# An expert layer streamed as whole row blocks in two column chunks, through a ring of 18 pieces

**Trace summary.** The page is one execution under the profiler, slowest core; times in us unless marked ns, Lnnn a source line. Parts: engine busy times, 40 slices in busy tenths (PEclk is TensorE's granted clock), DMA queues, the critical chain, the costliest instruction groups (busy, mean ns, idle before and its releaser), DMA issues.

```text
span 1331.4 us, 21131 instructions
## 1 busy us (share of the span) xinstructions
PE 1253.5 (94%) x8477; PEld 675.0 (51%) x8477; DVE 327.4 (25%) x577; ACT 274.4 (21%) x496; POOL 40.2 (3%) x74
## 2 busy tenths in 40 slices
PE   5999999998997999998899999999989999999994
PEld 4887888886975344342344444434323444443321
DVE  3686555538664000110010011001001001100102
ACT  3475444436541000100000010000000001000101
POOL 2200000003100000000000000000000000000000
PEclk9999999999997999999899999999979999999997
DMA  8527555543384999999999999999999999999993
GB/s 296 178 64 253 202 184 186 184 169 101 136 312 167 350 348 380 394 394 394 394 394 394 393 393 387 352 392 394 394 393 394 393 393 394 382 352 388 393 394 153
DMA packets 189954, 419.74 MB, mean 315 GB/s; under 512 B 12256, under 2 KB 35056, under 8 KB 189856
## 3 DMA queue, kind: packets, MB, share of 16 engines
q1 hardware_dynamic: 187744, 412.07, 83.2%
q0 software_dynamic: 2112, 6.33, 1.5%
HBM read 417.30 MB, written 1.05 MB: 314 GB/s over the span
## 4 chain that ended last, share of the span: by engine, by line
PE 82%; DMA 6%; SPq 6%; ACT 3%; DVE 2%; issue 1%; DVEq 0%; ACTq 0%
PE bank L1864 25%; PE bank L1895 12%; PE bank L1844 9%; PE bank L1478 8%; PE bank L1482 7%; PE bank L1481 7%; PE bank L1879 5%; SPq L567 4%; DMA ring<-in_w_down_e 3%; PE bank L1801 2%; PE bank L1825 2%; DMA ring<-in_w_up_e 2%; SPq L576 1%; DMA raw<-in_w_in 1%; PE bank L1907 1%
## 5 line engine op out<-in xcount | busy, mean ns | idle before, releaser
L1864 PE MATMUL bank<-ring,xT 128*64 128x512 f32 x1792 | 401.4, 600 | 3.3 <-DMA ring<-in_w_up_e 3.2
L1864 PEld LDWEIGHTS bank<-ring,xT 128*64 128x64 f32 x1792 | 124.2, 138 | 255.0 <-issue 246.8
L1895 PE MATMUL bank<-ring,aT_turned 128*64 128x512 f32 x896 | 203.1, 593 | 6.2 <-DMA ring<-in_w_down_e 6.2
L1389 DVE TENSOR_TENSOR acts_main<-sg_main,bank 128x256 f32<-128x256 f32 x56 | 23.6, 422 | 501.6 <-ACT sg_main L956 501.6
L1844 PE MATMUL bank<-ring,xT 128*32 128x256 f32 x2240 | 133.9, 390 | 8.0 <-DMA ring<-in_w_up_e 8.0
L1895 PEld LDWEIGHTS bank<-ring,aT_turned 128*64 128x64 f32 x896 | 63.8, 137 | 136.2 <-issue 128.1
L956 ACT ACTIVATE sg_main<-bank 128x256 f32<-128x256 f32 x56 | 21.5, 384 | 466.4 <-PE bank L1864 466.4
L1844 PEld LDWEIGHTS bank<-ring,xT 128*32 128x32 f32 x2240 | 69.5, 111 | 65.0 <-issue 13.0
L1879 PE MATMUL bank<-ring,aT_turned 128*32 128x256 f32 x1120 | 69.1, 387 | 7.6 <-DMA ring<-in_w_down_e 5.9
L1478 PE MATMUL bank<-hi,eT_hi 128*128 128x512 f32 x176 | 70.4, 400 | 1.7 <-DVE eT_lo L1245 1.7
L1482 PE MATMUL bank<-hi,eT_lo 128*128 128x512 f32 x176 | 68.8, 391 | 0.0
(11 more groups left out here) (231 smaller groups left out, 1310.4 us busy)
## 6 DMA issues: line engine op xcount, KB each, us to landing
ring<-in_w_gate_e SPq DMA_DIRECT2D x224, 512.0 KB, 10.4
ring<-in_w_up_e SPq DMA_DIRECT2D x224, 512.0 KB, 11.5
ring<-in_w_down_e SPq DMA_DIRECT2D x224, 512.0 KB, 10.6
raw<-in_w_gate_d SPq DMA_DIRECT2D x11, 1024.0 KB, 5.2
raw<-in_w_up_d SPq DMA_DIRECT2D x11, 1024.0 KB, 7.8
raw<-in_w_down_d SPq DMA_DIRECT2D x11, 1024.0 KB, 8.0
raw<-in_w_out SPq DMA_DIRECT2D x8, 1024.0 KB, 4.8
raw<-in_w_in SPq DMA_DIRECT2D x8, 960.0 KB, 10.3
```

The costliest lines, as they stand in the source:

```text
L1864: last = mm(A_MAIN[j * MAIN:(j + 1) * MAIN, :].rearrange("p (a n) -> p a n", a=2), xt[:, k, 0:MAIN], pair[:, :, j * GROW:(j + 1) * GROW], ...
L1895: last = mm(D_MAIN[j * MAIN:(j + 1) * MAIN, :], aT_turned[:, (k % 2) * P + (k // 2) * MAIN:(k % 2) * P + (k // 2 + 1) * MAIN], ring[s][:, ...
```

**Starting point.**

| | before |
|---|---|
| time, median of 3 runs | 1329.07 us (1328.12 to 1330.23) |
| profiled execution, its own time | 1333.19 us |
| span of the profile | 1331.4 us |
| mean granted TensorE clock | 0.976 |
| TensorE (PE) busy | 1253.5 us, 94% |
| VectorE (DVE) / ScalarE (ACT) busy | 327.4 us / 274.4 us |
| moved by the transfer engines | 419.74 MB, mean 315 GB/s |
| chain that ended last | PE 82%, DMA 6%, SyncE queue 6%, ACT 3%, DVE 2% |

**Reference program.**

```python
D_MODEL = 1024; SEQ = 256; N_EXPERTS = 8; TOP_K = 2; D_FF = 2816; D_FF_EXPERT = 3584

def swiglu(h, w_gate, w_up, w_down):
    return (jax.nn.silu(h @ w_gate) * (h @ w_up)) @ w_down

def moe_swiglu(h, w_router, w_gate, w_up, w_down):
    logits = jnp.einsum('bsd,de->bse', h, w_router).astype(jnp.float32)
    top_val, top_idx = lax.top_k(logits, TOP_K)
    gates = jax.nn.softmax(top_val, axis=-1)
    combine = jnp.sum(jax.nn.one_hot(top_idx, N_EXPERTS, dtype=jnp.float32) * gates[..., None],
                      axis=-2).astype(h.dtype)
    out = jnp.zeros_like(h)
    for e in range(N_EXPERTS):
        out = out + combine[..., e:e + 1] * swiglu(h, w_gate[e], w_up[e], w_down[e])
    return out

def reference(x, ...):
    for l in range(DEPTH):                      # DEPTH = 2
        h = rms_norm(x, attn_pre_g[l])
        ...                                     # attention and pooling heads, projected to mix
        x = x + rms_norm(mix, attn_post_g[l])
        h = rms_norm(x, ffn_pre_g[l])
        f = swiglu(h, ...) if l % 2 == 0 else moe_swiglu(h, ...)
        x = x + rms_norm(f, ffn_post_g[l])
    return x
```

**Change tried.** The expert's hidden width is cut into two chunks (2048 and 1536 columns). Within a chunk all of gate is multiplied and then all of up. A gate or up piece is one block of 128 rows, 8 or 6 KB per partition; a down piece is two row blocks, as before, but moved by one transfer instead of two. The ring has 18 slots, in whatever order the pieces come. Gate and up products have their own sets of PSUM banks, and the transposed activations go back into the up banks. The extra slots are done for four pieces and then the main slots for the same four, and so on. The gather for the next expert and the scatter for the one before stand between pieces of up. The buffers of the sort and the activations move to other addresses.

```diff
-EC = 512
-ECN = D_FFE // EC
+CHUNKS = (2048, 1536)
+ECN = len(CHUNKS)
+DOWN = tuple(f // (2 * P) for f in CHUNKS)
+VISIT = ECN * 2 * KD + sum(DOWN)
-RING_E = (0, 1, 6, 7, 12, 13, 15, 16, 14, 2, 8, 3, 9, 4)
+RING_E = (0, 1, 6, 7, 12, 13, 15, 16, 14, 2, 8, 3, 9, 4, 10, 5, 11, 17)
...
-    A_MAIN, A_EXTRA, D_MAIN, D_EXTRA, B_TURN, B_PG = bank[0], bank[1], bank[4], bank[5], bank[2], bank[3]
-    B_PAIR = (bank[6], bank[7])
+    G_MAIN, G_EXTRA, U_MAIN, U_EXTRA = (bank[0], bank[1]), bank[2], (bank[3], bank[4]), bank[5]
+    D_MAIN, D_EXTRA = bank[6], bank[7]
+    B_PAIR, B_PG = G_MAIN, G_EXTRA
...
             def ring_free(x, q):
-                if not isinstance(x, int) or q >= NRING:
+                if q >= NRING:
                     wait_used(sp, x, q - NRING)
...
-                elif q >= 8:
+                elif 8 <= q < 14:
                     sp.wait_ge(piece_used, base + (9, 9, 10, 10, 11, 11)[q - 8])
+                elif q == 14:
+                    wait_full(sp, 1, "o11")
...
+            def load_rows(x, e, kind, c):
+                src = {"gate": w_gate_e, "up": w_up_e}[kind]
+                a, n = sum(CHUNKS[0:c]), CHUNKS[c]
+                for k in range(KD):
+                    q = piece_no(x, kind, c, k)
+                    ring_free(x, q)
+                    s = slot_of(x, q)
+                    sp.dma_start(ring[s][:, 0:n], src[0, ts(e, 1), k * P:(k + 1) * P, a:a + n].rearrange("a p n -> p (a n)"))\
+                        .then_inc(weights_loaded[s], 16)
...
+                load_rows(visit, e_now, "gate", 0)
+                if visit:
+                    load_down(visit - 1, e_last, 1)
+                load_rows(visit, e_now, "up", 0)
+                load_rows(visit, e_now, "gate", 1)
+                load_down(visit, e_now, 0)
+                load_rows(visit, e_now, "up", 1)
+            load_down(EXPERTS - 1, e_now, 1)
...
+            def project(x, kind, c, ks):
+                xt = xT[x % 2 if isinstance(x, int) else 0]
+                main, extra = (G_MAIN, G_EXTRA) if kind == "gate" else (U_MAIN, U_EXTRA)
+                w = CHUNKS[c] // 4
+                if wide(x):
+                    for k in ks:
+                        piece = weights_of(x, piece_no(x, kind, c, k))
+                        for j in range(4):
+                            last = mm(extra[j * EXTRA:(j + 1) * EXTRA, 0:w], xt[:, k, MAIN:CAP], piece[:, j * w:(j + 1) * w],
+                                      start=(k == 0), stop=(k == KD - 1))
...
+                for k in ks:
+                    piece = weights_of(x, piece_no(x, kind, c, k))
+                    for s in range(2):
+                        for j in range(2):
+                            last = mm(main[s][j * MAIN:(j + 1) * MAIN, 0:w], xt[:, k, 0:MAIN],
+                                      piece[:, (2 * j + s) * w:(2 * j + s + 1) * w], start=(k == 0), stop=(k == KD - 1))
+                            if s:
+                                last.then_inc(weights_used[j], 1)
...
             def expert(x):
...
+                    project(x, "gate", c, FIRST_K)
                     if before is not None:
+                        turn_acts(*before)
+                    project(x, "gate", c, SECOND_K)
+                    if before is not None:
+                        sum_down(*before)
...
+                    project(x, "up", c, FIRST_K)
+                    pe.wait_ge(main_silu, n + 1)
+                    if c == 0 and not alone and x < EXPERTS - 1:
                         gather(x + 1)
+                    if c and not alone and x:
+                        scatter(x - 1, 1)
+                    project(x, "up", c, SECOND_K[0:2])
...
+                        scatter(x - 1, 0)
+                    if c:
                         turn_gates(x)
+                    project(x, "up", c, SECOND_K[2:])
```

More of the change, by code:

```diff
@@ L448, in wide_before, with piece_no, slot_of, loaded_at @@
         return sum(wide(i) for i in range(x)) if isinstance(x, int) else x - (EXPERTS - WIDE)
+    def piece_no(x, kind, c, i):
+        alone = not isinstance(x, int)
+        if kind == "down":
+            if alone:
+                return (3 * KD, 4 * KD + DOWN[0])[c] + i
+            if c == 0:
+                return x * VISIT + 3 * KD + i
+            return (x + 1) * VISIT + (KD if x < EXPERTS - 1 else 0) - DOWN[1] + i
+        if alone:
+            return {("gate", 0): 0, ("up", 0): KD, ("gate", 1): 2 * KD, ("up", 1): 3 * KD + DOWN[0]}[kind, c] + i
+        n = x * VISIT + {("gate", 0): 0, ("up", 0): KD, ("gate", 1): 2 * KD, ("up", 1): 3 * KD + DOWN[0]}[kind, c] + i
+        return n - (DOWN[1] if x and (kind, c) == ("gate", 0) else 0)
+    def slot_of(x, q):
+        return q % NRING
+    def loaded_at(x, q):
+        if isinstance(x, int):
+            return 16 * (q // NRING + 1)
+        each, before = (len(range(q % NRING, n, NRING)) for n in (VISIT, EXPERTS * VISIT))
+        return (x * each + (before - EXPERTS * each + q // NRING + 1)) * 16
+    def used_at(x, q):
+        return q + 1 if isinstance(x, int) else x * VISIT + (q + 1)
     def wait_used(eng, x, q):
         for j in range(2):
[L453 to L471, removed]
+            eng.wait_ge(weights_used[j], used_at(x, q))
     block = nc.Block()
@@ L559, in ring_free, with load_down @@
                     wait_full(sp, 1, f"a{HEADS - 1}")
-                elif q >= 8:
+                elif 8 <= q < 14:
                     sp.wait_ge(piece_used, base + (9, 9, 10, 10, 11, 11)[q - 8])
[L563 to L577, removed]
+                elif q == 14:
[9 more added lines that the diff above has]
+                        .then_inc(weights_loaded[s], 16)
+            def load_down(x, e, c):
+                for i in range(DOWN[c]):
+                    q = piece_no(x, "down", c, i)
+                    ring_free(x, q)
+                    s = slot_of(x, q)
+                    first = sum(CHUNKS[0:c]) + 2 * i * P
+                    sp.dma_start(ring[s][:, :].rearrange("p (k n) -> p k n", k=2),
+                                 w_down_e[0, ts(e, 1), first:first + 2 * P, :].rearrange("a (k p) n -> p (a k) n", p=P))\
                         .then_inc(weights_loaded[s], 16)
@@ L602, in _ @@
                     with sp.Fori(again * EXPERTS, (again + 1) * EXPERTS) as visit:
+                        e = visit - again * EXPERTS
                         for c in range(ECN):
[L604 to L609, removed]
+                            load_rows(visit, e, "gate", c)
+                            if c:
+                                load_down(visit, e, 0)
+                            load_rows(visit, e, "up", c)
+                        load_down(visit, e, 1)
             with sp.Else():
@@ L942, in front, with silu @@
                      B_PAIR[0][:, 0:4 * CAP].rearrange("p (k n) -> p k n", k=4)).then_inc(xT_front, 1)
[L944 to L956, removed]
+            def silu(x, c):
+                w = CHUNKS[c] // 4
+                if wide(x):
+                    m = wide_before(x) * ECN + c
+                    act.wait_ge(extra_full, m * 8 + 4)
+                    activation(acts_extra[:, 0:w], G_EXTRA[:, 0:w], ACT.Silu).then_inc(extra_silu, 1)
+                wait_used(act, x, piece_no(x, "gate", c, KD - 1))
+                activation(acts_main[:, 0:w], G_MAIN[0][:, 0:w], ACT.Silu)
+                activation(acts_main[:, w:2 * w], G_MAIN[1][:, 0:w], ACT.Silu).then_inc(main_silu, 1)
             def turned_acts(x, c):
+                w = CHUNKS[c] // 4
                 act.wait_ge(acts_turned, chunks_before(x) + c + 1)
-                n = GROW + (GWIDE if wide(x) else 0)
-                copy(aT_turned[:, 0:n], B_TURN[:, 0:n]).then_inc(aT_turned_ready, 1)
+                if wide(x):
+                    copy(aT_extra[:, 0:w], U_EXTRA[:, 0:w])
+                copy(aT_main[:, 0:w], U_MAIN[0][:, 0:w])
+                copy(aT_main[:, w:2 * w], U_MAIN[1][:, 0:w]).then_inc(aT_turned_ready, 1)
             def sums_out(x):
-                wait_used(act, x, d_piece(x, ECN - 1, 1)[2])
+                wait_used(act, x, piece_no(x, "down", 1, DOWN[1] - 1))
                 if not (isinstance(x, int) and x == 0):
@@ L982, in expert @@
                     front(x)
[L983 to L993, removed]
+                elif x:
+                    turned_acts(x - 1, 1)
+                silu(x, 0)
+                if not alone and x:
+                    sums_out(x - 1)
+                if not alone and x < EXPERTS - 1:
+                    front(x + 1)
+                turned_acts(x, 0)
+                silu(x, 1)
+                gates_turned(x)
                 if alone or x == EXPERTS - 1:
+                    turned_acts(x, 1)
                     sums_out(x)
@@ L1411, in expert @@
                     back(x)
[L1412 to L1417, removed]
-                    if c in (1, 2) and not alone and x:
-                        add(x - 1, c - 1)
```

(129 more changed lines are left out.)

125 lines of the change are left out of this document (43 added, 82 removed).

**Effect.** The edit saved 2.3% of the run time.

The kernel after takes 1298.49 us, the median of 4 runs (1297.14 to 1301.38). The kernel before took 1329.38 us beside it, and the ratio is 0.977 with a 95% interval of 0.975 to 0.979: 30.9 us or 2.3% faster. The forecast was 1311 us with a range of 1300 to 1324, so the direction was right and the size was not.

What follows compares the result with a forecast made beforehand. The weight stream, 352 MB at 394 GB/s, was taken to set the pace; 8 us before the first release, 9 in later shortfalls and 1 of TensorE work make 18, so 1329 becomes 1311 us, range 1300 to 1324.

Steps and rivals of the forecast that it cites:

- the direction: Whole kernel: faster, with a chance of 0.87, against same 0.04 and slower 0.09.
- 394 GB/s: Expert stage: the weight stream's unhindered rate, 393 to 394 GB/s in most slices, sets the pace for 352 MB.
- moved less well: Weight stream: with 8 and 6 KB row pieces, a rate 3% below 394 GB/s adds 26 us, ending near 1337 us.
- The ring's terms: Expert stage: eighteen pieces instead of fourteen save 8 us before the first release and 9 us later.
- the first pause: Stream halted from 412 to 428 us: 3.1 MB more before the first release, 8 us at 394 GB/s.
- two later shortfalls: Slices at 352 GB/s with their neighbours: the deeper ring covers their 4.3 and 5.1 us of lost transfer.
- The limit: Expert stage: the 18 us gain lies within 17.5 us of TensorE waits plus 4 us of saved work.
- The saving on extra-slot matmuls: TensorE, extra slots: widening matmuls from 256 to 512 or 384 columns saves about 8 us, by mean costs.
- The main matmuls at 384 columns: TensorE, main slots: narrower 384-column matmuls add about 4 us.
- the net 4 us: TensorE: 8 us saved on extra-slot matmuls less 4 us added on main ones; perhaps 1 us counts.
- the end: After 1310.4 us: the last two down blocks, copies, scatter and norm stay as they were.

**Why the prediction was wrong in its size.**

**The main cause is the faster stream, which the forecast held fixed.** The kernel became 30.9 us faster, and the forecast was 18. It took 394 GB/s as what the transfers can do and asked only where the stream of weights stands still. The change lets a transfer of gate or up weights find more bytes side by side in memory: such a run of bytes grew from 2 KB to 8 and 6 KB, and the stream went from 394 to 416 GB/s. With runs of 2 and 1.5 KB and all else as after, the kernel took 1328.0 us instead of 1298.5, so that 29.5 us hang on the length of the runs (some of it because 1.5 KB is shorter than anything in before, see the end of this section); with runs of 4 and 3 KB, in as many transfers as with the short ones, it took 1300.1 us at 407 GB/s. The step that failed is therefore the term that was not in the sum: "moved less well" stood there only as the way to a slower kernel, at 3% below 394, and the change of rate was 5.6% the other way. The evidence lay in the trace of before: its stream alternates between about 408 GB/s while the 4 KB runs of down move and 387 while the 2 KB runs of gate and up do. Windows of 4 us of the kernel before (us, busy of PE, PEld, DVE, ACT, POOL; clock, transfer share, GB/s):

```profile
568.00:572.00 4.00, 4.00 (x22) 1.29 (x18) 0.42 (x1) 0.38 (x1) 0.00 (x0) 1.00 1.03 408
572.00:576.00 4.00, 4.00 (x16) 1.33 (x14) 1.82 (x4) 0.37 (x1) 0.00 (x0) 1.00 1.04 387
584.00:588.00 4.00, 4.00 (x31) 2.93 (x28) 0.00 (x0) 0.85 (x2) 0.00 (x0) 1.00 1.03 409
```

**Why 394 to 416 weighs so much.** A visit is the work on one expert: a wide one has 32 extra token slots to multiply, a narrow one has not, and each needs the same 44.0 MB of weights. One round is a narrow and two wide visits, 132.1 MB. ScalarE copies the transposed gates once in each visit, and the times of this copy serve as marks. In the kernel after (start us, us, engine, line):

```profile
607.38 0.37 ACT L998 COPY pgT<-bank 96x256 f32<-96x256 f32 x1 [22.92 <-PE bank L1830]
...
722.69 0.37 ACT L998 COPY pgT<-bank 96x256 f32<-96x256 f32 x1 [34.70 <-PE bank L1830]
...
845.50 0.37 ACT L998 COPY pgT<-bank 96x256 f32<-96x256 f32 x1 [34.70 <-PE bank L1830]
...
935.81 0.37 ACT L998 COPY pgT<-bank 96x256 f32<-96x256 f32 x1 [22.92 <-PE bank L1830]
```

From 607.38 to 935.81 us are 328.4 us, without a wait for a piece, so TensorE uses 132.1 MB / 328.4 us = 402 GB/s. A stream of 389 or 394 is below that and binds once the first fill of the ring is used up; 407 and 416 are above it, and with enough pieces in the ring TensorE binds. By this reading 407 is as good as 416, as measured (1300.1 and 1298.5 us), and a deeper ring is worth little more than its first fill at the slow rate.

**The ring's terms came out near their sum, in part by luck.** The forecast gave the four more slots 8 us in the first pause (when the ring is full and nothing in it has been used yet) and 9 us in two later shortfalls, all at 394 GB/s. The first term was mis-added: sixteen pieces of 1.05 MB and two of 0.79 are 18.4 MB and not 17.8, which is 3.7 MB more than before and 9.3 us. At short runs, the nearest to the forecast's rate (389 GB/s), four slots fewer cost 8.8 us in all (9.9 in the stage), about that first pause alone. The later term came to almost nothing there: with short runs and 14 slots only one later slice of 33.3 us falls to 363 GB/s, and none to the 352 that before shows twice. At long runs the four slots gave 17.6 us (1316.1 us with a ring of 14, 1298.5 with 18; 14.2 us in the stage), near the 8 + 9 of the forecast but at a rate that it had ruled out and by another way: visits differ. From one wide visit's mark to the next are 122.8 us, 44.0 MB at 359 GB/s, and the stream gets ahead; the round leaves 82.8 us for the narrow one, 532 GB/s, and it lives on what lies in the ring. With 14 pieces less lies there. The marks of the kernel with 14 pieces:

```profile
612.80 0.37 ACT L998 COPY pgT<-bank 96x256 f32<-96x256 f32 x1 [22.92 <-PE bank L1830]
...
735.60 0.37 ACT L998 COPY pgT<-bank 96x256 f32<-96x256 f32 x1 [34.70 <-PE bank L1830]
```

The interval after the narrow visit is 122.8 us instead of 115.3, 7.5 us of waiting. The next round, whose marks are not shown, has 4.8 us more than after, and the end of the stage 1.9; these are the 14.2 us. The average over the stage, 847 us of stream at 416 GB/s against 857 us of TensorE, hides this: an expectation of under 3 us of waits, drawn from it, fell.

**The limit was set too low, and the clock was not in it.** The forecast bounded its sum of 18 us by 17.5 us of waits in three groups of matmuls and 4 us of saved TensorE time. In fact the stage became 32.1 us shorter. The waits for pieces were 23.3 us in all four groups, and TensorE's idle time fell by 23.9 us, from 26.2 to 2.3. Its busy time fell by 8.1 us, and for that the clock accounts: in windows with such waits and just behind them it was granted at less than full speed in before, and at 1.00 throughout the stage in after. Windows of before (us, busy of PE, PEld, DVE, ACT, POOL; clock, transfer share, GB/s):

```profile
630.00:640.00 10.00, 8.84 (x52) 2.92 (x54) 0.29 (x1) 0.28 (x1) 0.00 (x0) 0.66 1.04 398
650.00:660.00 10.00, 7.09 (x60) 2.42 (x50) 0.29 (x1) 0.28 (x1) 0.00 (x0) 0.83 1.04 390
960.00:970.00 10.00, 7.25 (x50) 2.36 (x50) 0.42 (x1) 0.40 (x2) 0.00 (x0) 0.90 1.05 389
970.00:980.00 10.00, 8.48 (x48) 2.76 (x50) 0.29 (x1) 0.28 (x1) 0.00 (x0) 0.59 1.04 398
```

With the window from 990 to 1000 us (busy 7.04 us, clock 0.83) these are all the windows of the stage that fall short of 1.00. An estimate from them, busy time times the missing share of the clock, gives some 10 us (3.0, 1.2, 0.7, 3.5 and 1.2). So 24 us of idle time and 10 of clock went, and TensorE's own work became some 2 us longer: 24 + 10 - 2 is the 32 us.

**The saving on extra-slot matmuls is not there.** The forecast took 8 us off them, from mean busy times of 239 ns for four at 256 columns and 448 ns for a pair at 512. Both count groups of records, and a matmul leaves two. In one unbroken stretch of before, 16 groups of four records at 256 columns take 3.66 us; in after, 8 groups of four at 512, the same number of columns, take 3.64:

```profile
740.31 3.66 PE L1844 MATMUL bank<-ring,xT 128*32 128x256 f32 x64
```

```profile
429.92 3.64 PE L1860 MATMUL bank<-ring,xT 128*32 128x512 f32 x32
```

The cost per column is the same, 229 and 455 ns a group, and the busy time of these matmuls fell only from 133.9 to 130.6 us in the page. The forecast set 239 ns of extra-slot matmuls against 448 ns of main ones. The main matmuls at 384 columns, for which 4 us were added, cost 5.38 us per 16 pairs of records against 7.09 at 512 in before, in proportion to their columns but for 1%:

```profile
507.14 5.38 PE L1868 MATMUL bank<-ring,xT 128*64 128x384 f32 x32
```

```profile
745.63 7.09 PE L1864 MATMUL bank<-ring,xT 128*64 128x512 f32 x32
```

Between two wide visits without waits the kernel before needs 120.9 us and after 122.8, so TensorE's own work in a wide visit did not become less, and neither the 8 us nor the net 4 us are there. Where the 1.9 us arise was not tried.

**What held.** The direction, the shorter first pause (8.8 us for four slots at short runs, where the forecast said 8), and the end, 19.0 us from the last down matmul before and 18.8 after.

**How large a part is the rate alone?** The short-run kernels have 1.5 KB runs in the second chunk, which before has not. 352.3 MB at 389 GB/s take 906 us, at 394 894 us; by this estimate 12 of the 29.5 us are due to runs shorter than those of before, and a kernel with 2 KB runs throughout would take about 1316 us. Then the change itself splits into some 13 us for ring and order, where the forecast had 18, and some 18 us for the rate, where it had nothing. The split is rough. With the ring of 14 the same estimate leaves 20.6 - 12 = 9 us for the rate, while the kernel before, with its ring of 14, its old order and transfers cut to half of their bytes, so that pieces arrived as fast as from a 416 GB/s stream, gained 17 us (1312.0 against 1329.2); and no run here has exactly 2 KB runs in the new order. That the rate decides between most of the gain and none is shown, its exact share is not.

**What to carry to other kernels.**

Ask of each change to a weight layout how many bytes in a row a transfer then finds, and price it from a trace in which two such lengths stand side by side; a stream that looks saturated can still gain several per cent. Then compare the stream with what the consumer uses over a full round of heavy and light visits: below that rate, buffers give only their first fill; above it, they must hold what the light visit takes beyond the stream, and an average over the stage does not show that. Add to the waits what the clock loses behind them, here 10 us to 24. Costs of single instructions are better read from an unbroken stretch than from a page's mean of busy time.

**What the runs showed of the hardware that was not expected.**

The rate rises with the length of a run, at full transfer share (1.01 to 1.06) in every case: 373 GB/s in windows of 1.5 KB runs, 387 at 2 KB, 407 to 409 at 4 and 3 KB, 412 to 421 at 8 and 6 KB. The Trainium skill, "DMA: Bandwidth & Descriptors", section "Specifications", puts the least size for line rate at 512 B; here 2 KB runs stay 8% below the 421 GB/s that 8 and 6 KB runs reached, and the measurement decides. The same page, section "Where 436 GB/s comes from", gives 435 GB/s as the ceiling of the fabric, and 421 is below it.

Transfers into 64 of the 128 partitions run at about half the rate. With the lower half alone the stream was 208 GB/s at a share of 1.06, where the same kernel with full transfers had 394. When the two halves took turns in the kernel after, it was 260 GB/s in the expert stage instead of 391, and even the fastest execution was 33% slower (1725.7 against 1298.5 us). The Trainium skill, "SBUF — State Buffer", section "Door 1: The DMA port swizzle", says that partitions 0 to 63 reach only half of the 16 ports; by that rule, the trace agrees.

Waits of at most 1.8 us each were followed by stretches at the lower of TensorE's two clock levels (1.2 instead of 2.4 GHz). In the kernel before, TensorE was busy 7.25 of the 10 us from 960 us on; the granted clock was 0.90 there, 0.59 in the next 10 us, though TensorE was busy for 8.48 of them, and 1.00 from 980 us on, where it was busy throughout. Sixteen records of extra-slot matmuls took 1.94 us at the lower level, where 64 take 3.66 us at the upper. Not every such wait does it: with long runs and a ring of 14, TensorE waited 11.5 us for pieces, up to 1.4 us at a time, and the clock stayed at 1.00 throughout the stage. It did so in the kernel after as well, without such waits.
